# A streaming encoder step on 8 cores: x, modulation and weights moved in 1 MB transfers of two pieces

### What is the reference?

```python
mod = c_act @ ada_w + ada_b                        # sh1, sc1, gt1, sh2, sc2, gt2
hn = rmsnorm(x, norm1_g) * (1 + sc1) + sh1
proj = hn @ w_in                                   # pb, pc, ph, q, k, v, z, a, b, ga, gb
ya = (pb * causal_dwconv(pc * ph)) @ w_a_out
q, k, v = split(silu(causal_dwconv(q, k, v)))      # q, k normalized per head
o, s_new = gated_delta_rule(q, k, v, g, beta, s0)  # 8 heads, chunks of 64 tokens
yb = (rmsnorm(o) * silu(z)) @ w_b_out
x = x + gt1 * ((sigmoid(ga) * ya + sigmoid(gb) * yb) @ w_o)
hn = rmsnorm(x, norm2_g) * (1 + sc2) + sh2
x = x + gt2 * (relu(hn @ w_ff1) ** 2 @ w_ff2)
y = rmsnorm(x, final_norm_g) * (1 + scf) + shf     # scf, shf from c_act @ final_ada_w
```

### What does the change do?

Two pieces of neighbouring use share one transfer and a pair of neighbouring slots. The 24 pairs of K and V's stage are (0, 3), (1, 2), (4, 5) of each unit's six pieces: both halves of the unit's weights, then modulation pieces two by two; from there on pieces are paired in order. `AHEAD` goes from 4 transfers to 2. A pair of slots is refilled when its second piece has been used; whoever needs one piece waits for the whole pair. x comes in 2 transfers, the first modulation pieces in 8.

```diff
--- before.py
+++ after.py
@@ -77,7 +77,7 @@
 ADA_BURST = 4
 
 BY_BANKS = 3
-AHEAD = 4
+AHEAD = 2
 LAST_CONVS = {0: 20, 1: 21, 5: 22, 9: 23}
 Q_LAG = 7
 DVE_TIME, ACT_TIME = (1, 3, 5, 7, 9, 11, 14, 17), range(STEPS)
@@ -202,12 +202,13 @@
     w_hi = sb("w_hi", [P, PARTS, D], F32R, at=r_ring + RAW * D * 4)
     w_lo = sb("w_lo", [P, PARTS, D], F32R, at=r_ring + (RAW + PARTS) * D * 4)
 
-    raw_at = [raw[:, i, :] for i in range(RAW)] + \
-        [sb(f"raw_{i}", [P, D], at=r_hn + i * D * 4)[:, :] for i in range(HN_RAW)] + \
-        [sb(f"raw_{HN_RAW + i}", [P, D], at=r_ring + (RAW + i) * D * 4)[:, :] for i in range(2 * PARTS)]
+    raw_pair_at = [raw[:, 2 * i:2 * i + 2, :] for i in range(RAW // 2)] + \
+        [sb(f"raw_{i}", [P, 2, D], at=r_hn + 2 * i * D * 4)[:, :, :] for i in range(HN_RAW // 2)] + \
+        [sb(f"raw_{HN_RAW // 2 + i}", [P, 2, D], at=r_ring + (RAW + 2 * i) * D * 4)[:, :, :] for i in range(PARTS)]
+    raw_at = [pair_at[:, e, :] for pair_at in raw_pair_at for e in range(2)]
     hi_at, lo_at = ([t[:, i, :] for i in range(PARTS)] for t in (w_hi, w_lo))
-    ada0_w = [sb(f"ada0_w{m}", [P, D], at=r_ring + m * D * 4) for m in range(RAW + 2 * PARTS)]
-    ada0_w += [sb(f"ada0_w{len(ada0_w) + i}", [P, D], at=r_hn + i * D * 4) for i in range(2 * KT - len(ada0_w))]
+    ada0_w = [sb(f"ada0_w{m}", [P, 2, D], at=r_ring + 2 * m * D * 4) for m in range(RAW // 2 + PARTS)]
+    ada0_w += [sb(f"ada0_w{len(ada0_w) + i}", [P, 2, D], at=r_hn + 2 * i * D * 4) for i in range(KT - len(ada0_w))]
     assert cur[0] <= nc.sbuf_usable_end, (cur[0], nc.sbuf_usable_end)
 
     gp = nc.alloc_psum_tensor("gp", [P, 4, 512], F32)
@@ -241,9 +242,9 @@
         for name in group.split():
             S[name] = nc.alloc_semaphore(name)
     pair_free = [nc.alloc_semaphore(f"pair_free{i}") for i in range(2)]
-    x_full = [nc.alloc_semaphore(f"x_full{i}") for i in range(4)]
-    raw_full = [nc.alloc_semaphore(f"raw_full{i}") for i in range(RAW + MORE_RAW)]
-    ada0_full = [nc.alloc_semaphore(f"ada0_full{i}") for i in range(2 * KT)]
+    x_full = [nc.alloc_semaphore(f"x_full{i}") for i in range(2)]
+    raw_full = [nc.alloc_semaphore(f"raw_full{i}") for i in range((RAW + MORE_RAW) // 2)]
+    ada0_full = [nc.alloc_semaphore(f"ada0_full{i}") for i in range(KT)]
 
     A = t_in
     w_in = A["w_in"][0]
@@ -311,7 +312,16 @@
 
 
 
-    RAW0 = pos(B_Q, 0) + RAW
+    transfers = []
+    for n, pr in enumerate(KV_UNITS):
+        first = n * (2 + ADA_BURST)
+        transfers += [(first, first + 3), (first + 1, first + 2), (first + 4, first + 5)]
+        assert [stream[i][0] for i in range(first, first + 6)] == [WEIGHT, ADA, ADA] * 2
+    transfers += [(i, i + 1) for i in range(2 * len(transfers), N_PIECES, 2)]
+
+    def transfer_of(i):
+
+        return next(n for n, two in enumerate(transfers) if i in two)
 
     def ring_places(n, first, old, more):
         order = [old + i for i in range(more)] + [(first + i) % old for i in range(old)]
@@ -322,28 +332,37 @@
             last[p] = i
         return place, before
 
-    raw_place, raw_before = ring_places(N_PIECES, RAW0, RAW, MORE_RAW)
+    pair_place, pair_before = ring_places(len(transfers), transfer_of(pos(B_Q, 0)) + RAW // 2, RAW // 2, MORE_RAW // 2)
+    raw_place = [2 * pair_place[transfer_of(i)] + transfers[transfer_of(i)].index(i) for i in range(N_PIECES)]
+    pair_fills = [16 * pair_place[:n + 1].count(pair_place[n]) for n in range(len(transfers))]
     part_place = [f % PARTS for f in range(N_SPLIT)]
-    raw_fills = [16 * raw_place[:i + 1].count(raw_place[i]) for i in range(N_PIECES)]
 
 
     def lo_made(eng, f):
 
         eng.wait_ge(S["lo_done"], f + 1)
 
-    def piece_source(i):
+    def pair_source(n):
+        i, i2 = transfers[n]
         if stream[i][0] == ADA:
+            assert stream[i2] == (ADA, stream[i][1] + 1)
             r, k = divmod(stream[i][1], KT)
             w, c = (A["ada_w"][0], r * D) if r < 6 else (A["final_ada_w"], (r - 6) * D)
-            return by_k(w)[:, k, c:c + D]
+            return by_k(w)[:, k:k + 2, c:c + D]
         (w, row, col), q = blocks_w[stream[i][1]], stream[i][2]
+        assert stream[i2] == (WEIGHT, stream[i][1], q + 1) and q % 2 == 0
         if is_kv(i):
-            return by_k(w)[:, 4 * (q % 2):4 * (q % 2) + 4, col + 256 * (q // 2):col + 256 * (q // 2) + 256]
-        return by_k(w)[:, row // P + q, col:col + D]
-
-    def raw_piece(i):
-        t = raw_at[raw_place[i]]
-        return t.rearrange("p (k c) -> p k c", k=4) if is_kv(i) else t
+            return by_k(w)[:, :, col + 256 * (q // 2):col + 256 * (q // 2) + 256]
+        return by_k(w)[:, row // P + q:row // P + q + 2, col:col + D]
+
+    def raw_pair(n):
+        t = raw_pair_at[pair_place[n]]
+        return t.rearrange("p e (k c) -> p (e k) c", k=4) if is_kv(transfers[n][0]) else t
+
+    def landed(eng, i):
+
+        n = transfer_of(i)
+        eng.wait_ge(raw_full[pair_place[n]], pair_fills[n])
 
     def used(eng, i):
 
@@ -470,35 +489,35 @@
     @block.sync
     def _(sp):
         ada_v = by_k(A["ada_w"][0])
-        for t in range(4):
-            sp.dma_start(x_tok[:, t, :], A["x"][t * P:(t + 1) * P, :]).then_inc(x_full[t], 16)
-
-        for m in range(2 * KT):
-            j, k = divmod(m, KT)
+        for t in range(2):
+            sp.dma_start(x_tok[:, 2 * t:2 * t + 2, :], A["x"][2 * t * P:(2 * t + 2) * P, :].rearrange("(t p) n -> p t n", p=P))\
+                .then_inc(x_full[t], 16)
+
+        for m in range(KT):
+            j, k = divmod(2 * m, KT)
             r = ADA_FIRST[j]
-            sp.dma_start(ada0_w[m][:, :], ada_v[:, k, r * D:(r + 1) * D]).then_inc(ada0_full[m], 16)
-        def load(i):
-
-            j = raw_before[i]
-            if i < RAW:
-                sp.wait_ge(S["ada_used"], i + 1)
-            elif j is None:
+            sp.dma_start(ada0_w[m][:, :, :], ada_v[:, k:k + 2, r * D:(r + 1) * D]).then_inc(ada0_full[m], 16)
+
+        def load(n):
+
+            before = pair_before[n]
+            if n < RAW // 2:
+                sp.wait_ge(S["ada_used"], 2 * n + 2)
+            elif before is None:
 
                 block_ready(sp, B_V)
                 sp.wait_ge(S["h_split"], KT)
-            elif j in SPLIT:
-
-                lo_made(sp, part(j))
+            elif transfers[before][0] in SPLIT:
+
+                lo_made(sp, part(transfers[before][1]))
             else:
-                used(sp, j)
-            if RAW <= i < pos(B_WA, 0):
-                sp.wait_ge(raw_full[raw_place[i - AHEAD]], raw_fills[i - AHEAD])
-            sp.dma_start(raw_piece(i), piece_source(i)).then_inc(raw_full[raw_place[i]], 16)
-
-
-
-        for i in range(N_PIECES):
-            load(i)
+                used(sp, transfers[before][1])
+            if RAW // 2 <= n < transfer_of(pos(B_WA, 0)):
+                sp.wait_ge(raw_full[pair_place[n - AHEAD]], pair_fills[n - AHEAD])
+            sp.dma_start(raw_pair(n), pair_source(n)).then_inc(raw_full[pair_place[n]], 16)
+
+        for n in range(len(transfers)):
+            load(n)
 
         sp.wait_ge(S["s_done"], NCH + 1)
         sp.dma_start(t_out["s"].rearrange("h k v -> k h v"), st[:, :, :]).then_inc(S["state_out"], 16)
@@ -655,7 +674,7 @@
                 lo_made(pe, f)
                 w = (hi_at[part_place[f]], lo_at[part_place[f]])
             else:
-                pe.wait_ge(raw_full[raw_place[i]], raw_fills[i])
+                landed(pe, i)
                 w = (raw_at[raw_place[i]],)
             return [t.rearrange("p (k c) -> p k c", k=4) for t in w] if is_kv(i) else w
 
@@ -705,8 +724,9 @@
         pe.wait_ge(S["c_act"], 1)
         for m in range(2 * KT):
             j, k = divmod(m, KT)
-            pe.wait_ge(ada0_full[m], 16)
-            ada_products((B1, B0)[j], ada0_w[m], 0, k, k == 0, k == KT - 1).then_inc(S["ada_used"], 1)
+            if m % 2 == 0:
+                pe.wait_ge(ada0_full[m // 2], 16)
+            ada_products((B1, B0)[j], ada0_w[m // 2][:, m % 2, :], 0, k, k == 0, k == KT - 1).then_inc(S["ada_used"], 1)
             if m == 2:
                 turn_tokens()
             elif m == KT + 1:
@@ -1104,7 +1124,7 @@
         vec_rows("ada_b", A["ada_b"].rearrange("l (n p) -> (l n) p", p=P)[0:2 * KT, :], "rows1_in")
 
         def slot_squares(t):
-            act.wait_ge(x_full[t], 16)
+            act.wait_ge(x_full[t // 2], 16)
             ch.link(AC(sq_tok[:, :], x_tok[:, t, :], ACT.Square, accum_out=stat[:, t:t + 1]))
 
 
@@ -1141,7 +1161,7 @@
         def split(f):
 
             i = SPLIT[f]
-            act.wait_ge(raw_full[raw_place[i]], raw_fills[i])
+            landed(act, i)
             if f >= PARTS:
                 used(act, SPLIT[f - PARTS])
             AC(hi_at[part_place[f]], raw_at[raw_place[i]], ACT.Copy).then_inc(S["hi_done"], 1)
```

### Where does the old version spend its time?

The page is one execution under the profiler, slowest core; times in us unless marked ns, Lnnn a source line. Parts: engine busy times, 40 slices in busy tenths (PEclk is TensorE's granted clock), DMA queues, the critical chain, the costliest instruction groups (busy, mean ns, idle before and its releaser), DMA issues.

```text
span 556.3 us, 16365 instructions; the slowest of 8 cores (535.0 to 556.3 us)
## 1 busy us (share of the span) xinstructions
PE 483.4 (87%) x7461; PEld 319.2 (57%) x7461; DVE 202.3 (36%) x328; ACT 131.8 (24%) x250; POOL 59.9 (11%) x127
## 2 busy tenths in 40 slices
PE   0767998999999698996988799988979969999993
PEld 0414566777777465564655566655665646657652
DVE  0007245565652844563258125712452130000003
ACT  5634047544341111010310003020131120101001
POOL 7200000110000320041100410132000000000000
PEclk9955999999999788997799989998989988999997
DMA  8995456675776999866566944587508996999930
GB/s 225 324 322 183 130 175 197 220 216 175 228 241 222 277 320 298 280 144 158 160 199 168 307 147 156 163 290 274 180 36 272 320 304 213 334 305 355 406 115 24
DMA packets 43639, 126.08 MB, mean 227 GB/s; under 512 B 4457, under 2 KB 15378, under 8 KB 43570
## 3 DMA queue, kind: packets, MB, share of 16 engines
q1 hardware_dynamic: 40382, 120.28, 66.7%
q0 software_dynamic: 1344, 3.64, 2.9%
q10 hardware_dynamic: 1844, 1.11, 0.8%
HBM read 124.09 MB, written 0.92 MB: 225 GB/s over the span
## 4 chain that ended last, share of the span: by engine, by line
PE 73%; DMA 9%; DVE 7%; issue 5%; ACT 3%; SPq 2%; DVEq 0%
PE gp L950 29%; PE gp L665 12%; PE dp L950 7%; PE dp L874 5%; DMA ada_w<-in_ada_w 4%; DMA raw<-in_w_in 4%; PE dp L883 3%; PE dp L683 2%; PE dp L920 2%; PE dp L885 1%; PE dp L908 1%; PE dp L933 1%; PE gp L683 1%; DMA raw<-in_ada_w 1%; DVE acc L1426 1%
## 5 line engine op out<-in xcount | busy, mean ns | idle before, releaser
L950 PE MATMUL gp<-raw,own_h 128*32 128x256 f32 x1344 | 95.3, 418 | 3.1 <-issue 3.1
L950 PEld LDWEIGHTS gp<-raw,own_h 128*32 128x32 f32 x1344 | 41.1, 117 | 33.3 <-issue 13.9
L665 PE MATMUL gp<-hn_hi,w_hi 128*128 128x512 f32 x112 | 46.3, 413 | 1.7 <-DVE w_lo L1381 1.7
L1529 DVE TENSOR_TENSOR mm<-mm,dp 128x256 f32<-128x256 f32 x36 | 13.7, 419 | 88.0 <-PE dp L885 88.0
L665 PE MATMUL gp<-hn_lo,w_hi 128*128 128x512 f32 x112 | 45.0, 402 | 0.0
L665 PE MATMUL gp<-hn_hi,w_lo 128*128 128x512 f32 x112 | 44.9, 401 | 0.0
L950 PE MATMUL gp<-raw,hT 128*32 128x256 f32 x768 | 44.4, 389 | 0.4 <-ACT hT L1314 0.4
L950 PE MATMUL dp<-raw,f 128*32 128x256 f32 x768 | 42.9, 379 | 0.0
L1426 DVE SCALAR_TENSOR_TENSOR acc<-xp,vecs,acc 128x512 f32<-128x512 f32 x48 | 38.8, 808 | 1.7
L874 PE MATMUL dp<-mm,nb 64*64 64x32 f32 x640 | 26.5, 234 | 13.8 <-issue 9.2
L874 PEld LDWEIGHTS dp<-mm,nb 64*64 64x64 f32 x640 | 23.9, 151 | 23.2 <-issue 23.2
(11 more groups left out here) (268 smaller groups left out, 650.4 us busy)
## 6 DMA issues: line engine op xcount, KB each, us to landing
raw<-in_w_in SPq DMA_DIRECT2D x72, 512.0 KB, 6.1
raw<-in_w_ff SPq DMA_DIRECT2D x64, 512.0 KB, 9.5
raw<-in_ada_w SPq DMA_DIRECT2D x32, 512.0 KB, 5.9
ada_w<-in_ada_w SPq DMA_DIRECT2D x16, 512.0 KB, 21.6
raw<-in_final_ada_w SPq DMA_DIRECT2D x16, 512.0 KB, 7.3
raw<-in_w_a_out SPq DMA_DIRECT2D x8, 512.0 KB, 6.3
raw<-in_w_b_out SPq DMA_DIRECT2D x8, 512.0 KB, 5.4
raw<-in_w_o SPq DMA_DIRECT2D x8, 512.0 KB, 5.2
```

What stands on the lines that cost most here:

```text
L665: last = T_.matmul(out, lhs, rhs, start=start and n == 0, stop=stop and n == len(pairs) - 1)
L950: last = T_.matmul(out[SR * q:SR * q + SR, s, :], lhs[:, s * SSTEP:s * SSTEP + SR], w[:, q * QT:(q + 1) * QT], start=start and s % 2 == 0, ...
L1529: last = TT(m, m, cols(dp[:, 2 + t, 0:n * HP * CH], l, t), ALU.add)
```

### What were the times without the change?

| | |
|---|---|
| time, median of 2 runs | 553.38 us (552.01 to 554.75) |
| profiled execution, its own time | 558.14 us |
| its span on the slowest core | 556.3 us |
| spans of the eight cores | 535.0 to 556.3 us |
| TensorE busy | 483.4 us (87%) |
| VectorE, ScalarE, GpSimd busy | 202.3, 131.8, 59.9 us |
| moved by DMA | 126.08 MB, mean 227 GB/s |
| landing of a 0.5 MB load, median | 5.2 to 9.5 us by tensor; 21.6 us for the first 16 modulation pieces |

### What was expected?

TensorE was taken to bound nearly all of the kernel, the loads only the start. About +0.5 to +1 us at the start and -1.7 us from earlier splits gave net -1 us, from 553.4 to 552.5 us; range 545.5 to 558.5 us.

### What happened to the run time?

The kernel now needs 3.8% more time.

The changed kernel took 577.7 us (median), the kernel before 554.3 us in the same rounds: 1.038 times as long, interval 1.032 to 1.0445. The forecast was 552.5 us. In some executions one die runs at a lower granted clock and the time is longer; ratios, and times given with a number of executions, are of executions without that, of which the changed kernel has eight, with a median of 575.4 us.

A forecast was written before the change was run, and what follows sets the result against it.

The forecast's parts named there:

- the stage from 97 to 180 us at nothing: From 97 to 180 us: TensorE busy for all 83 us, DMA engines 69%, so transfer size and lead change nothing.
- The fourth weight half: ScalarE awaited it for 15.6 us, until 72.4 us; it would now come with the third, whose slot is free earlier.
- the forecast's gain of 1.7 us: From 62 to 97 us: earlier splits end TensorE's 2.6 us wait for a low part; about -1.7 us, all its idle time.
- as much may be under way as before: Loads throughout: the bytes and what may be under way, four pieces, stay the same.
- The start was to cost 0.5 to 1 us: Start: paired last modulation pieces cost about +1.1 us, overlapping a first split 1.3 us later; together +0.5 to +1 us.
- The rival with which the forecast allowed 558 us: Start: first pair lands at 50.4 instead of 45.7 us, everything behind 4.7 us later; no chance of its own given.
- The stretch from the output products on: From 415 us on: TensorE busy for 127 of 142 us, loads running ahead, so transfer size and lead change nothing.

### Why was the prediction wrong?

The changed kernel is 3.8% slower, because the two weight halves of a K or V unit now share a transfer and a pair of slots. The pair can be asked for only when the later of the two low parts is made, and in this program that closes a loop: load, split of the first half, convolutions of an earlier unit behind that split on ScalarE and VectorE, split of the second half, next load. One turn of it takes 17.3 to 27.3 us, where TensorE went from unit to unit in 13.6 to 17.0 us before. On core 5 five turns took 104.9 us instead of 83.5 us, 21.4 us more. (The end of K and V, below, is the start of the stage's last product of two high parts, the median of the eight cores.)

- The forecast put the stage from 97 to 180 us at nothing, as TensorE is busy for all 83 us there and one slot more or less of lead would not lie on the path: this is the step that failed. A busy share of 100% says that the feed keeps up; it does not say by how much it may be delayed. SyncE's own waits and the order of ScalarE's work had to be read for that. With the two halves alone in one transfer, all else as before, K and V end at 194.5 us instead of 174.0 us and the kernel takes 1.0305 times as long.
- The fourth weight half was to come with the third, in a slot that is free earlier. For the second unit the fourth did come earlier: it was split at 61.1 us instead of 72.4 us on core 5. For the units behind it is the other way round: a pair is free only when its later half is free. SyncE waited 60.2 us for low parts, before 1.2 us. With a second pair of slots for these weights, so that the pair need not wait for the unit just before, K and V end at 174.9 us and the time is 1.008 times that of before, with every transfer still 1 MB.
- The splits, and what stands behind them, were to move ahead and to take away TensorE's wait for low parts, 2.6 us; that was the forecast's gain of 1.7 us. The wait grew to 15.2 us, and from 62 to 97 us TensorE stood idle for 4.9 us instead of 1.7 us. The order was named, but not followed round: a split that waits for a load holds up the convolutions behind it in ScalarE's order, and these hold up the split that frees the slot. With the first half's split moved behind the convolutions, K and V end at 170.5 us although all transfers and shared slots are kept.
- That as much may be under way as before, two transfers of two pieces, was right as far as tried. With the second pair of slots, two transfers under way cost the stage 0.9 us.
- The start was to cost 0.5 to 1 us. It did not. The products of the last modulation pair did take longer, 1.94 us instead of 1.08 us, but began 1.3 us earlier, at 41.6 us on core 5. The first product of the second unit starts at 69.5 us instead of 71.6 us (medians of the eight cores), likely because the second half of the first unit is split at 48.8 us instead of 50.4 us (core 5). The sign was wrong, but 2 us is little beside the loss. No run isolated it.
- The rival with which the forecast allowed 558 us, a first pair that lands only at 50.4 us, did not come: its split began at 45.8 us.
- The stretch from the output products on came as forecast: 263 GB/s and 260 GB/s, TensorE busy for 125.8 of 140 us and 127.3 of 142 us.

The Trainium skill, page "DMA: Bandwidth & Descriptors", section "Bandwidth", asks for transfers of 1 MiB or more to reach 75% of the peak, as measured there with loads issued by GpSimd. No run here shows a gain from that. From 97 to 180 us the DMA engines are busy for 69% of the time before and for 53% in the changed kernel, so what counts there is when a load is asked for and how soon its first half can be used.

What stays open: the last 0.8% with the second pair of slots. It arises between the end of K and V (174.9 us instead of 174.0 us) and the first output product (408.8 us instead of 404.9 us). The pairs behind K and V are not shown to be its cause: with these pairs kept and the K/V halves as before, the first output product starts at 405.6 us, and one execution took 556.0 us. The K/V halves alone in one transfer cost 1.0305 times the time before and the whole change 1.038, but the intervals overlap (1.021 to 1.040, 1.032 to 1.0445). It is also open whether moving the split would bring back the whole time: the kernel with it took 569.0 us and the kernel before 567.8 us in the same rounds.

### What carries over to other kernels?

Before two buffers are merged into one transfer, ask when the later of the two comes free, and what stands between its landing and that moment in the order of every engine that works on it. If this way leads back to the same load, add up one turn and compare it with the time of the engine that bounds the stage: here 17.3 to 27.3 us against 13.6 to 17.0 us. If the turn is longer, give the pair a second place, or move the work that waits for the load behind the work that does not. Both brought the end of the stage back here (174.9 us and 170.5 us, before 174.0 us); the whole time came back to within 0.8% with the second place, and was not shown to come back with the move.

### What did the runs show of the hardware?

A waiting TensorE was also a slower one. From 97 to 180 us its mean granted clock was 0.89 in the changed kernel on core 5, against 0.98 before, and 1.00 in the run with the split moved (slowest core), where it stood without a gap from 97 to 170 us. One wait shows it: in the changed kernel TensorE stood still for 3.4 us until 119.1 us, and from 119.0 to 121.8 us the granted clock was 0.50, the level of 1.2 GHz, with a new product every 0.43 us. From 122.4 us on it was 1.00, the level of 2.4 GHz, with a product every 0.23 us. In the loop above TensorE has no link, so this was not counted as a cause; no run separated it.
